# A mixture of experts in float32r halves: split weight slots, expert 0 split early

## The diff under test

The expert products use float32r halves, as the output stage does: three products (high by high, high by low, low by high) for one. VectorE no longer works on the token tiles; it splits the weights of each expert into two slots of halves. There are three raw buffers: one for expert 0, one for odd and one for the other even experts. Experts 0 and 1 are loaded and expert 0 is split in the output stage, whose h buffer is now two tiles deep. Expert 2 is loaded in the routing stage, the others in the expert stage. ScalarE takes over the evacuations, GpSimd makes the low halves of the token and hidden tiles and the gating product. TensorE's order of work is changed, and it loads its registers behind the gate products of the tile before.

```diff
+        K["Wh"], K["Wl"] = rows_at(1, "W_hi", 2, F32R), rows_at(3, "W_lo", 2, F32R)
+        K["Wraw"] = [rows_at(4, "W_first", 1), rows_at(5, "W1_raw", 1), rows_at(0, "W2_raw", 1)]
...
# output stage, SyncE
+                if 1 <= i <= 6:
+                    load_expert_part(sp, A, K, (i - 1) // 3, (i - 1) % 3)
...
# output stage, VectorE
+                if i in (5, 6):
+                    dve.wait_ge(K["gu_in"][0], 32)
+                    split_rows(dve, K, 0, KC // 2 * (i - 5), KC // 2)
+                if i == 7:
+                    dve.wait_ge(K["wd_in"][0], 16)
+                    split_rows(dve, K, 0, KC, 4)
...
# routing stage, SyncE
-            for e in range(BUFFERS):
-                load_expert(sp, A, K, e, e)
+            for part in range(3):
+                load_expert_part(sp, A, K, 2, part)
...
+def raw_of(K, e):
+    return K["Wraw"][2 - e % 2 if e else 0]
...
+def split_rows(dve, K, e, first, n):
+
+    rows = slice(EROWS * (1 - e % 2) + first, EROWS * (1 - e % 2) + first + n)
+    high, low, raw = K["Wh"][:, rows, :], K["Wl"][:, rows, :], raw_of(K, e)[:, first:first + n, :]
+    dve.tensor_copy(high, raw)
+    dve.drain()
+    return dve.tensor_tensor(low, raw, high.bitcast(F32), ALU.subtract)
...
# expert stage, SyncE and VectorE
+            for e in range(3, E):
+                sp.wait_ge(gu_split, e - 1)
+                for part in range(2):
+                    load_expert_part(sp, A, K, e, part)
+                sp.wait_ge(wd_split, e - 1)
+                load_expert_part(sp, A, K, e, 2)
...
+            for e in range(1, E):
+                nth = e // 2 + 1
+                if e >= 2:
+                    ends = dve.value_load(K["ends"][0:1, e - 2:e - 1], min_val=0, max_val=SLOTS)
+                dve.wait_ge(K["gu_in"][e % 2], 32 * nth)
+                if e >= 2:
+                    dve.wait_ge(gu_done, ends + 1)
+                split_rows(dve, K, e, 0, KC // 2)
+                split_rows(dve, K, e, KC // 2, KC // 2).then_inc(gu_split, 1)
+                dve.wait_ge(K["wd_in"][e % 2], 16 * nth)
+                if e >= 2:
+                    dve.wait_ge(y_made, ends + 1)
+                split_rows(dve, K, e, KC, 4).then_inc(wd_split, 1)
...
# expert stage, GpSimd
+            def rest_of_rows(j, par):
+                pool.wait_ge(x_placed, j + 1)
+                high, low, raw = XT[par]
+                pool.tensor_tensor(low, raw, high.bitcast(F32), ALU.subtract).then_inc(x_split, 1)
...
+            def store(j):
+                pool.wait_ge(y_done, 2 * (j + 1) + 1)
                 if j:
...
+                    pool.wait_ge(y_out[1 - j % 2], 16 * ((j - 1) // 2 + 1))
+                add(j % 2, K["into"][:, j:j + 1])
+
+            def tile(j, ahead=True):
+                hidden(j, j % 2)
+                if ahead:
+                    pool.wait_ge(turned, j + 2)
+                    gather(j + 3, (j + 1) % 2)
+                rest_of_hidden(j, j % 2)
+                if j:
+                    store(j - 1)
+                rest_of_rows(j + 2, j % 2)
...
# expert stage, TensorE
+            def gates(j, par, b, e):
+                high, low, _ = XT[par]
+                pe.wait_ge(x_split, j + 1)
+                pe.wait_ge(gu_split, e + 1)
+                for k in range(KC):
+                    wh, wl = (K[part][:, bass.ds(b + k, 1), :] for part in ("Wh", "Wl"))
+                    pe.matmul(psum[:, 2 + par, :], high[:, k, :], wh, start=(k == 0), stop=False)
+                    pe.matmul(psum[:, 2 + par, :], high[:, k, :], wl, start=False, stop=False)
+                    mm = pe.matmul(psum[:, 2 + par, :], low[:, k, :], wh, start=False, stop=(k == KC - 1))
+                mm.then_inc(gu_done, 1)
+
+            def step(i, par, start=False, ahead=True):
...
+                if not start:
+                    before = (buffer_of(j - 1), expert_of(j - 1))
+                after = (buffer_of(j + 1), expert_of(j + 1))
+                if not start:
+                    down(j - 1, 1 - par, *before)
+                if ahead:
+                    turn(i + 1, par)
                 turn_hidden(j, par)
+                gates(j + 1, 1 - par, *after)
...
# expert stage, ScalarE
+            def place(j, par, first=False):
+                high, _, raw = XT[par]
+                act.wait_ge(turned, j + 1)
+                if not first:
+                    act.wait_ge(gu_done, j)
+                act.activation(high.rearrange("p a b -> p (a b)"), psum[:, 0:2, :].rearrange("p a b -> p (a b)"), ACT.Copy)
+                act.activation(raw.rearrange("p a b -> p (a b)"), psum[:, 0:2, :].rearrange("p a b -> p (a b)"), ACT.Copy).then_inc(x_placed, 1)
```

More of the change, by code:

```diff
@@ L39 @@
 AT_PAIR = AT_BRANCH
-BUFFERS = 4
+EROWS = KC + 4
+EWORDS = 512 * EROWS
+AT_SLOTS = WORDS - 6 * EWORDS
 FEWEST = -(-2 * TOK // P)
@@ L208, in build @@
         phase_merge(nc, A, K, out, sb, psum)
-        sb.free((SMALL, AT_PAIR), (AT_PAIR + 6 * D, WORDS))
-        phase_output(nc, A, K, out, sb, psum)
[L212 to L217, removed]
+        rows_at = lambda nth, name, n, dt=F32: sb.at(AT_SLOTS + EWORDS * nth, name, n * EROWS, 512, dt=dt)
+        K["Wh"], K["Wl"] = rows_at(1, "W_hi", 2, F32R), rows_at(3, "W_lo", 2, F32R)
+        K["Wraw"] = [rows_at(4, "W_first", 1), rows_at(5, "W1_raw", 1), rows_at(0, "W2_raw", 1)]
+        K["gu_in"], K["wd_in"] = [sem(f"expert_gu_in{b}") for b in range(2)], [sem(f"expert_wd_in{b}") for b in range(2)]
+        sb.free((SMALL, AT_PAIR), (AT_PAIR + 6 * D, AT_SLOTS + 2 * EWORDS), (AT_SLOTS + 3 * EWORDS, AT_SLOTS + 4 * EWORDS))
+        phase_output(nc, A, K, out, sb, psum)
+        K["into"], K["share"], K["last_into"] = K["knorm"][:, 0:SLOTS].bitcast(I32), K["combine"][:, 0:SLOTS], K["combine"][:, SLOTS:SLOTS + 4].bitcast(I32)
+        sb.free((SMALL, AT_SLOTS))
         phase_route(nc, A, K, sb, psum)
-        sb.free((SMALL, start))
+        sb.free((SMALL, AT_SLOTS))
         phase_experts(nc, A, K, out, sb, psum)
@@ L1951, in _ @@
                 sp.wait_ge(hn_out[q], 16 * (5 - q))
-            sp.wait_ge(h_out, 16 * NT)
+                sp.wait_ge(h_out[q], 16 * (5 - q))
         @block.tensor
@@ L2008, in norm @@
                     act.wait_ge(hn_done, i)
[L2009 removed]
+                act.activation(hs[:r], H[:r, i % 2, :], ACT.Copy, scale=rstd[:r, i:i + 1]).then_inc(scaled, 1)
             def place(i):
@@ L2065, in _ @@
                     dve.wait_ge(x_in[i % 2], 32 if i == 0 else 16 * (i // 2 + (2 if i % 2 == 0 else 1)))
-                    dve.tensor_tensor(H[:r, i, :], psum[:r, 2 * (i % 2):2 * (i % 2) + 2, :].rearrange("p a b -> p (a b)"),
+                    if i >= 2:
+                        dve.wait_ge(scaled, i - 1)
+                        dve.wait_ge(h_out[i % 2], 16 * (i // 2))
+                    dve.tensor_tensor(H[:r, i % 2, :], psum[:r, 2 * (i % 2):2 * (i % 2) + 2, :].rearrange("p a b -> p (a b)"),
                                       x[:r, i % 2, :], ALU.add).then_inc(h_done, 1)
@@ L2260, in _ @@
             dve.tensor_copy(K["before_last"], last)
-            dve.tensor_copy(eidb, eid)
             D_()
[L2263 to L2268, removed]
+            dve.tensor_scalar(eidb, K["expert"], 1, None, ALU.bitwise_and)
+            D_()
+            dve.tensor_scalar(K["buffer"], eidb, -EROWS, EROWS, ALU.mult, ALU.add)
             dve.wait_ge(table_made, 1)
@@ L2278, in _, with load_expert_part @@
             dve.tensor_copy(K["into"], empty)
[L2281 to L2285, removed]
+def raw_of(K, e):
+    return K["Wraw"][2 - e % 2 if e else 0]
+def load_expert_part(sp, A, K, e, part):
+    raw = raw_of(K, e)
+    if part < 2:
+        sp.dma_start(raw[:, 0:KC, FF * part:FF * part + FF], A[("w_gate", "w_up")[part]][0, e].rearrange("(k p) n -> p k n", p=P)).then_inc(K["gu_in"][e % 2], 16)
+    else:
+        sp.dma_start(raw[:, KC:, :].rearrange("p (k a) n -> p k (a n)", a=2), A["w_down"][0, e].rearrange("(k p) n -> p k n", p=P)).then_inc(K["wd_in"][e % 2], 16)
+def split_rows(dve, K, e, first, n):
[4 more added lines that the diff above has]
+    return dve.tensor_tensor(low, raw, high.bitcast(F32), ALU.subtract)
 def phase_experts(nc, A, K, out, sb, psum):
@@ L2295, in phase_experts @@
         x_in, y_out = pair("x_in"), pair("y_out")
[L2296 to L2300, removed]
+        gu_split, wd_split, into_copied = sem("gu_split"), sem("wd_split"), sem("into_copied")
+        turned, x_placed, x_split, gu_done, activated, h_done, h_turned, h_placed, h_split, y_made, y_done = (
+            sem(n) for n in ("turned", "x_placed", "x_split", "gu_done", "activated", "h_done", "h_turned", "h_placed", "h_split", "y_made", "y_done"))
+        X, XT, HT = [sb("X", D) for _ in range(2)], [sb.halves("XT", KC, P) for _ in range(2)], [sb.halves("hT", 2, P) for _ in range(2)]
+        hg, up, Y = [sb("hg", FF) for _ in range(2)], [sb("up", FF) for _ in range(2)], [sb("Y", D) for _ in range(2)]
         block = st.enter_context(nc.Block())
```

(192 more changed lines are left out.)

14 lines of the change are left out of this document (6 added, 8 removed).

## What the kernel has to compute

```python
def hier_moe(x, w_rg, b_rg, w_re, b_re, w_gate, w_up, w_down):
    ...
    gate = p_g * top_p / jnp.sum(top_p, axis=-1, keepdims=True)
    eid = g_idx[..., None] * EXPERTS_PER_GROUP + top_i
    combine = jnp.sum(jax.nn.one_hot(eid, N_EXPERTS, dtype=jnp.float32) * gate[..., None], axis=-2)
    h = jax.nn.silu(jnp.einsum('btd,edf->btef', x, w_gate)) * jnp.einsum('btd,edf->btef', x, w_up)
    return jnp.einsum('btef,efd->btd', h * combine[..., None].astype(h.dtype), w_down)
...
    h = x + merged @ w_o
    out = h + hier_moe(rmsnorm(h, norm2_w), w_router_group, b_router_group,
                       w_router_expert, b_router_expert, w_gate, w_up, w_down)
```

## Baseline

| What | Value |
|---|---|
| Time, median of 3 runs | 1722.03 us (1719.48 to 1723.04) |
| The profiled execution's own time, and its span | 1720.72 us, 1719.1 us |
| TensorE busy | 1485.2 us (86%) |
| VectorE, ScalarE, GpSimd busy | 676.6, 513.4, 292.8 us |
| Window 1450 to 1500 us: TensorE, VectorE, ScalarE, GpSimd busy | 50.00, 9.23, 5.02, 12.82 us |
| The same window: granted clock, DMA share, GB/s | 1.00, 0.97, 309 |
| Window 1380 to 1719 us, longest TensorE wait: first transposes, for the gather | 11.6 us |

### Its profile

One profiled execution on the slowest core, in us unless ns is written; L12 is line 12 of the kernel. 1 busy time (PEld: TensorE's weight loads), 2 busy tenths in 40 slices (PEclk: granted clock), 3 DMA queues, 4 the chain that ended last, 5 costly groups with the idle time before them and its releaser, 6 DMA issues. The chain is left out here.

```text
span 1719.1 us, 26280 instructions
## 1 busy us (share of the span) xinstructions
PE 1485.2 (86%) x9351; PEld 1115.3 (65%) x9352; DVE 676.6 (39%) x1536; ACT 513.4 (30%) x1206; POOL 292.8 (17%) x509
## 2 busy tenths in 40 slices
PE   5999899976888888866777999999799459999996
PEld 3555555555878787764557999999577334444442
DVE  4544665574655555453313221212422332112211
ACT  2433343343655555542223111110322101011100
POOL 1000110112333333322320000000000001222121
PEclk8999999987899999987888999999899769999998
DMA  7002200031010201207945222112344566979863
GB/s 234 1 1 66 92 28 14 23 93 50 7 56 9 67 9 53 86 29 248 332 122 180 67 59 83 55 51 87 118 144 140 191 227 202 295 232 274 236 177 49
DMA packets 155618, 192.73 MB, mean 112 GB/s; under 512 B 13608, under 2 KB 125743, under 8 KB 155503
## 3 DMA queue, kind: packets, MB, share of 16 engines
q1 hardware_dynamic: 142894, 147.16, 26.4%
q0 software_dynamic: 12608, 44.05, 9.6%
HBM read 152.18 MB, written 39.79 MB: 112 GB/s over the span
## 5 line engine op out<-in xcount | busy, mean ns | idle before, releaser
L2409 PE MATMUL psum<-GU,XT 128*128 x416 | 185.6, 599 | 5.8 <-issue 4.2
L2409 PEld LDWEIGHTS psum<-GU,XT 128*128 128x128 f32 x416 | 77.7, 192 | 95.2 <-issue 94.8
L1804 PE MATMUL psum<-x_hi,Wg_hi 128*128 128x368 f32 x384 | 127.8, 333 | 9.2 <-DVE Wg_lo L1864 9.2
L1805 PE MATMUL psum<-x_lo,Wg_hi 128*128 128x368 f32 x384 | 127.9, 333 | 0.0
L1806 PE MATMUL psum<-x_hi,Wg_lo 128*128 128x368 f32 x384 | 127.3, 332 | 0.0
L536 PE MATMUL psum<-xT,Wr 128*128 128x368 f32 x384 | 124.4, 478 | 3.0 <-PEq L241 3.0
L541 PE MATMUL psum<-Wr,xT 128*128 128x512 f32 (+1 forms) x288 | 126.6, 592 | 0.0
L1061 PE MATMUL psum<-Wa_hi,x_hi 128*128 128x384 f32 (+1 forms) x288 | 105.3, 365 | 20.2 <-DVE Wa_lo L1309 9.8
L1888 DVE TENSOR_TENSOR g<-g,psum 128x368 f32<-128x368 f32 x48 | 23.6, 534 | 205.4 <-PE psum L1818 205.4
L536 PEld LDWEIGHTS psum<-xT,Wr 128*128 128x128 f32 x384 | 72.8, 193 | 48.2 <-issue 8.4
L1062 PE MATMUL psum<-Wa_lo,x_hi 128*128 128x384 f32 (+1 forms) x288 | 101.7, 353 | 0.0
(11 more groups left out here) (365 smaller groups left out, 3064.7 us busy)
## 6 DMA issues: line engine op xcount, KB each, us to landing
Kp<-cache_k SPq DMA_DIRECT2D x64, 256.0 KB, 5.0
Vp<-cache_v POOLq DMA_DIRECT2D x64, 256.0 KB, 4.9
GU<-w_gate SPq DMA_DIRECT2D x16, 1024.0 KB, 5.7
GU<-w_up SPq DMA_DIRECT2D x16, 1024.0 KB, 12.7
Wd<-w_down SPq DMA_DIRECT2D x16, 1024.0 KB, 13.7
Wr<-w_in SPq DMA_DIRECT2D x8, 1024.0 KB, 7.6
Wg<-w_in SPq DMA_DIRECT2D x16, 512.0 KB, 5.2
Wa<-w_in SPq DMA_DIRECT2D x12, 512.0 KB, 5.5
```

Of the source, the lines that this page charges most:

```text
L1804: pe.matmul(banks[j], wh[:, k, half(j)], xh[:, k, chunk(n)], start=(k == 0), stop=False)
L1805: pe.matmul(banks[j], wh[:, k, half(j)], xl[:, k, chunk(n)], start=False, stop=False)
L2409: mm = pe.matmul(psum[:, 2 + par, :], XT[par][:, k, :], K["GU"][:, bass.ds(KC * b + k, 1), :], start=(k == 0), stop=(k == KC - 1))
```

## Expected

TensorE was taken to bound the expert stage. Shorter products (50 us) and an earlier first gather (7 us) gain 57 us; new limits (20 us) and the output-stage split with the end chain (4 us) cost 24: 1722 - 57 + 24 = 1689 us, range 1668 to 1718.

## On the chip

Run time stayed within half a per cent, up by 0.3%.

The changed kernel takes 1727.23 us (median of 17 runs, 1724.25 to 1737.6), the kernel before, run beside it, 1722.11 us (17 runs). The ratio is 1.003, with a 95% interval of 1.0017 to 1.0043: slightly slower. The profiled execution has a span of 1727.3 us, 8.2 us more than before. One run of the kernel before, beside the later experiments, took 1812.01 us in a slower state of the chip (granted clock 0.827) and is left out of all medians and ratios.

What follows compares the result with a forecast made beforehand.

Steps and rivals of the forecast that it cites:

- Shorter products: Expert stage: 36 float32r products replace 12 float32 ones, a tile needs 9.6 us, not 11.56; 50 us less over 26 tiles.
- The sum of new limits, 20 us: Expert stage: one-tile experts wait for VectorE's weight splits, and gathers and stores land later; 20 us lost for both.
- The split of expert 0 in the output stage, within 4 us: Output stage: the split put there, together with the longer chain at the end, costs 4 us.
- the longer chain at the end: End of the kernel: a longer chain, priced at 4 us together with the split put into the output stage.
- 7 us back at the head of the expert stage: First transposes waited 11.6 us for a gather behind four experts' weights; with one expert loaded there, 7 us return.
- The named way to the other side: Expert stage: GpSimd waits for stores landing in 12 us, a tile takes 12.3 us, kernel near 1734 us; slower 0.11.

## Review

### Why the prediction was wrong

The forecast was 1689 us (1668 to 1718), the measured time 1727.23 us: 0.3% slower than before and not 2% faster.

- **Shorter products: right.** The forecast put three float32r products at 0.69 us and a tile at 9.6 us. Three products take 0.70 us; with VectorE's splits cut down to 8 of each 512 columns a tile took about 9.5 us and the kernel 1685.55 us. Even then the stretch from the first to the last transposes of the expert stage was 40.5 us shorter than before (262.5 against 303.0 us), and not 50 us; 4.0 us of the rest lie between the first transposes and the first product, the remainder was not taken apart.
- **The sum of new limits, 20 us: wrong, and this is the main cause.** The prediction priced the weight splits at 11 to 15 us of VectorE per expert (they took 3 x (1.74 + 3.13) = 14.6 us, and 10.5 us where nothing disturbed them) and counted only TensorE's wait for them, besides transfers that land later. In its sum GpSimd's three new operations had no price, nor had what the splits do to GpSimd. In place of 20 us the splits took back all that the products gained in the expert stage: from the first to the last transposes it took 303.0 us, as before.
  - What the runs showed: VectorE's subtraction of two SBUF operands and GpSimd's operations run in turns. The gather went from 0.98 to 2.67 us, the store from 1.59 to 2.76 us, and GpSimd's five operations added up to 10.8 us per tile, above the 9.6 us forecast for TensorE. With both split operations reading an unused bank of PSUM, where TensorE's products land, in place of the raw weights in SBUF, so that VectorE's undisturbed time was even longer (13.7 us), the gather took 1.04 and the store 1.60 us, and the kernel 1707.54 us, 20 us less. With only the copy reading PSUM, and the subtraction both operands from SBUF, it took 1727.68 us; with only the subtraction reading PSUM 1706.15 us. So the source of the subtraction's first operand is worth the 20 us, whichever way the copy reads.
  - The section "Who interferes with whom" of the Trainium skill's page "SBUF — State Buffer" states this rule: a VectorE instruction with two SBUF inputs contends with a GpSimd instruction that reads SBUF, and the second to issue blocks until the first is done. The trace agrees: with the copies reading PSUM, a subtraction begun while GpSimd made the low half of a token tile took 4.78 us in place of 2.29 us, to 1496.92, and GpSimd's gating product hg, begun at 1494.04 during that subtraction, ended 0.56 us behind it.
  - Cutting the splits down gave 22 us more than reading PSUM, 1685.55 us, 18.6 us of it between the first and the last transposes of the expert stage. TensorE's waits for the low weight halves, 12.4 us with PSUM as the source, were then 0. This points to VectorE's own time as the cause of most of that part, but no run shows it apart.
  - One reading of a row was off without harm: the 1.22 us that the prediction took for a subtraction of 1024 words belongs to a multiplication of that size; a subtraction, the low half of a merged tile, takes 1.23 us.
- **The split of expert 0 in the output stage, within 4 us: wrong.** These 4 us were to cover the longer chain at the end too, which took 1.0 us, but by the end of the output stage the kernel was 10.65 us late. VectorE's idle time there lies ahead of the low half of the next merged tile, and the split was put behind it: a 3.5 us split then delayed the score copy, and TensorE waited 4.59 us. With the split put ahead the wait was 1.09 us and 6.4 us came back in the profile, which the timed medians (1725.19 against 1727.23 us) do not resolve. The cause of the other 4.2 us stays open; some 3.3 us of them were there before the first split.
- **7 us back at the head of the expert stage, from a gather that no longer lands behind four experts' weights: half right, then lost.** The wait for the first gather fell from 11.6 to 7.8 us. But from the first transposes to the first product it takes 7.35 us, where it took 3.49 us: two ScalarE copies and GpSimd's low half of the token tile now stand between.
- **The named way to the other side: the right engine, the wrong reason.** The prediction feared that GpSimd, waiting for stores that land late, would make a tile 12.3 us and the kernel 1734 us. That this is near the measured time is luck. Landings did grow from 8.7 to 10.4 us and took 17.4% of the chain from 1400 us on; but with odd and even stores made independent the kernel took 1725.72 us. TensorE did wait for GpSimd (14.4 us for the gating product, beside 11.1 us for VectorE's low weight halves), but because GpSimd's operations were lengthened and not because of the landing.

### What to carry to other kernels

When work is moved to an idle engine, add up that engine's whole round per tile, its transfer instructions included, and compare it with the round of the engine that is to be the bound; then ask what each engine's work does to the other's. Before VectorE and GpSimd get elementwise work on SBUF in the same stage, see which operands come from where: here a subtraction with one operand in PSUM, beside copies from PSUM, left GpSimd's operations at their undisturbed lengths. A long share of landing in the chain is a hint and not a proof; take the wait away and see.

### What the runs showed of the hardware

- XT_lo, a subtraction of 1024 words a partition on GpSimd, took 2.94 us by its record beside a VectorE with almost nothing to split. VectorE's subtraction of 1024 words took 1.23 us.
- The blocking goes both ways: VectorE's subtraction of 2048 words, 2.29 us undisturbed, took 3.13 us in the mean of the changed kernel. The copy of 2048 words, 1.22 us undisturbed, took 1.74 us.
- GpSimd's indirect transfers were lengthened as well: with the subtraction reading two SBUF operands and the copy reading PSUM the store took 2.50 us and the gather 1.32 us, with both reading PSUM 1.60 and 1.04 us.
- A wait also cost clock here: behind the 4.59 us in which TensorE waited for the score copy the granted clock was 0.50 of full speed (the 1.2 GHz level) from 1321.70 to 1326.00 us, and the 16 score products took 3.75 us, where 16 such products later in the same stage took 1.95 us at full clock (1353.78 us, granted 1.00).
